# Two tables for the experts' scattered sums instead of one, and another order of the first transposes

**Profile.** The page is one execution under the profiler, slowest core; times in us unless marked ns, Lnnn a source line. Parts: engine busy times, 40 slices in busy tenths (PEclk is TensorE's granted clock), DMA queues, the critical chain, the costliest instruction groups (busy, mean ns, idle before and its releaser), DMA issues.

```text
span 981.3 us, 20818 instructions
## 1 busy us (share of the span) xinstructions
PE 860.2 (88%) x7579; PEld 628.1 (64%) x7579; DVE 466.2 (48%) x1252; ACT 273.1 (28%) x521; POOL 170.8 (17%) x178
## 2 busy tenths in 40 slices
PE   3799999999998999999888988898898888889880
PEld 2699999999997987346545545554554555555440
DVE  2656889899968474623223232322323232222224
ACT  4644444443284120012112112211211121111122
POOL 2000000000000001022123232323232232222210
PEclk9899999999999989999989999998999899999995
DMA  9975558878876249679999999999999999999932
GB/s 332 304 237 152 176 176 291 270 256 308 275 272 227 80 185 403 221 291 343 368 394 394 382 390 398 400 391 395 395 396 388 398 390 380 403 392 389 374 141 94
DMA packets 99843, 305.55 MB, mean 311 GB/s; under 512 B 11459, under 2 KB 51459, under 8 KB 74796
## 3 DMA queue, kind: packets, MB, share of 16 engines
q1 hardware_dynamic: 87275, 281.63, 76.0%
q0 software_dynamic: 12016, 21.78, 8.4%
q10 hardware_dynamic: 499, 1.40, 0.4%
HBM read 301.86 MB, written 21.97 MB: 330 GB/s over the span
## 4 chain that ended last, share of the span: by engine, by line
PE 45%; DMA 41%; issue 5%; DVE 5%; ACT 1%; SPq 1%; POOLq 0%; POOL 0%; ACTq 0%; DVEq 0%
PE psum L765 25%; DMA wexp<-in_e_up 24%; DMA y_even<-mT,scatter_row 13%; PE psum L1040 5%; PE psum L769 3%; PE psum L1037 3%; PE psum L784 2%; PE psum L1079 2%; DMA wexp<-in_ada_w 1%; DMA wexp<-in_w_in 1%; PE psum L952 1%; DMA xn<-h_table,idx 1%; PE psum L1007 1%; DVE wexp_r L1467 1%; PE psum L1042 1%
## 5 line engine op out<-in xcount | busy, mean ns | idle before, releaser
L765 PE MATMUL psum<-xn_r,wexp_r 128*128 128x264 f32 x1024 | 192.2, 288 | 3.2 <-DVE wexp_r L1467 2.4
L765 PEld LDWEIGHTS psum<-xn_r,wexp_r 128*128 128x128 f32 x1024 | 160.9, 190 | 4.6 <-DVE wexp_r L1467 3.8
L689 POOL DMA_INDIRECT y_even<-mT,scatter_row x64 | 92.6, 1446 | 386.4 <-DMA y_even<-mT,scatter_row 102.2
L1040 PE MATMUL psum<-wexp,mid 128*128 128x512 f32 x304 | 143.0, 617 | 13.3 <-DMA wexp<-in_e_up 12.5
L765 PE MATMUL psum<-hT_r,wexp_r 128*128 128x264 f32 x512 | 146.0, 285 | 0.0
L1885 DVE SCALAR_TENSOR_TENSOR hT<-psum,gcol,hT 128x256 f32<-128x256 f32 (+1 forms) x64 | 26.7, 417 | 222.0 <-ACT hT L1374 213.8
L1467 DVE TENSOR_TENSOR wexp_r<-wexp,wexp_r 128x1024 fp32r<-128x1024 f32 x88 | 106.3, 1217 | 23.6 <-ACT wexp_r L1218 23.5
L1218 ACT ACTIVATE wexp_r<-wexp 128x1024 fp32r<-128x1024 f32 x88 | 92.2, 1054 | 51.6 <-PE psum L765 41.4
L1040 PEld LDWEIGHTS psum<-wexp,mid 128*128 128x128 f32 x304 | 56.6, 196 | 76.0 <-issue 74.9
L765 PEld LDWEIGHTS psum<-hT_r,wexp_r 128*128 128x128 f32 x512 | 97.5, 190 | 0.1
L1037 PE MATMUL psum<-wexp,mid 128*32 128x128 f32 x1920 | 75.6, 301 | 24.1 <-DMA wexp<-in_e_up 24.0
(11 more groups left out here) (294 smaller groups left out, 1067.8 us busy)
## 6 DMA issues: line engine op xcount, KB each, us to landing
wexp<-in_e_gate SPq DMA_DIRECT2D x64, 1024.0 KB
wexp<-in_e_up SPq DMA_DIRECT2D x64, 1024.0 KB
wexp<-in_e_down SPq DMA_DIRECT2D x64, 1024.0 KB
wexp<-in_w_in SPq DMA_DIRECT2D x32, 1024.0 KB, 6.3
mid<-in_ada_w SPq DMA_DIRECT2D x8, 2048.0 KB, 9.7
wexp<-in_ada_w SPq DMA_DIRECT2D x4, 2048.0 KB, 20.3
wexp<-in_w_branch SPq DMA_DIRECT2D x8, 1024.0 KB, 6.0
wexp<-in_w_out SPq DMA_DIRECT2D x4, 1024.0 KB, 5.7
```

What stands on the lines that cost most here:

```text
L689: g.indirect_dma_start(out=y_even, out_offset=bass.IndirectOffsetOnAxis(ap=scatter_row[0:n, j, :].bitcast(mybir.dt.uint32), axis=0), in_=y ...
L765: last = mm(out, a[x], b[y], start=start and x == y == 0, stop=stop and x == 1)
L1040: last = mm(psum[:, j % 2, :].rearrange("p (a f) -> p a f", a=2), x[:, k, :], w[:, k], start=(k == 0), stop=(k == KT - 1))
```

**Old kernel.**

| | us |
|---|---|
| median of 3 runs | 983.04 (981.66 to 984.06) |
| profiled execution | 983.04, span 981.3 |
| TensorE busy with matmuls | 860.2 (88%) |
| VectorE, ScalarE, GpSimd busy | 466.2, 273.1, 170.8 |
| scatter issues on GpSimd, 64 | 92.6 |

**Reference program.**

```python
mod = (silu(c) @ ada_w + ada_b)                      # six parts: shift, scale, gate, twice
h = rmsnorm(x, norm1_g) * (1 + scale1) + shift1
x = x + gate1 * token_mixer(h, ...)                  # w_in, four branches, w_out
h = rmsnorm(x, norm2_g) * (1 + scale2) + shift2
# 64 SwiGLU experts, the 8 best of each row, and a shared expert
routed = einsum('nef,efd->nd', silu(hg) * hu * gates[:, :, None], e_down)
x = x + gate2 * (routed + shared)
y = rmsnorm(x, final_g)                              # the output
```

**Patch.** Jobs at odd places of a body add to a second table, `y_odd`, which is also zeroed beforehand; each table has its own semaphore, and a scatter waits only for the last one into its own table. At the end the even table is loaded when its last scatter is done, multiplied and added on VectorE, all three tiles, and then the odd one: two tiles on VectorE and the tile of the samples on GpSimd. The final tiles go in the order 0, 1, 2 instead of 2, 0, 1. At the start TensorE turns the parameters and x before the first product with `ada_w`, not behind it, and VectorE copies the parameters before it normalises x.

```diff
-    out = ["cT", ("ada", 0)] + [("hT", k) for k in range(KT)]
-    out += ["prow0", ("ada", 1), ("modT", 0), ...
+    out = ["cT", "prow0"] + [("hT", k) for k in range(KT)]
+    out += [("ada", 0), ("ada", 1), ("modT", 0), ...
...
-        fin_y = wexp[:, 1, 0:3 * D].rearrange("p (t d) -> p t d", t=3)
+        fin_y = wexp[:, 1, :].rearrange("p (a t d) -> p a t d", a=2, t=3)
...
-            for table in (y_even,):
+            for table in (y_even, y_odd):
...
+            sp.wait_ge(S["down_done"], 2 * (NE - 2))
+            sp.wait_ge(scattered[0], 16 * (NE // 2))
+            for t, (t0, n) in enumerate(TILES):
+                sp.dma_start(fin_y[0:n, 0, t], y_even[t0:t0 + n]).then_inc(S["even_load"], 16)
             sp.wait_ge(S["down_done"], 2 * NE)
             extra_passes(sp, extra)
             sp.wait_ge(S["moe_done"], 1)
-            sp.wait_ge(S["scattered"], 16 * NE)
-            for t in FINAL_ORDER:
+            for t in (2, 0, 1):
                 t0, n = TILES[t]
-                sp.dma_start(fin_y[0:n, t], y_even[t0:t0 + n]).then_inc(fin_ld[t], 16)
+                sp.dma_start(fin_y[0:n, 1, t], y_odd[t0:t0 + n]).then_inc(fin_ld[t], 16)
...
             def scatter(i, j):
-                need(pool, S["scattered"], 16 * e)
+                need(pool, scattered[j % 2], 16 * (2 * i + j // 2))
...
-                g.indirect_dma_start(out=y_even, ...
+                g.indirect_dma_start(out=(y_even, y_odd)[j % 2], ...
...
# GpSimd, at the end
+            t, n = 2, NS
+            pool.wait_ge(fin_ld[t], 16)
+            link(g.tensor_tensor(out=fin_y[0:n, 1, t], in0=fin_y[0:n, 1, t], in1=rows_of(3, t, n, 0, D), op=ALU.mult))
+            pool.wait_ge(S["even_taken"], 3)
+            g.tensor_tensor(out=x_sb[0:n, t, :], in0=x_sb[0:n, t, :], in1=fin_y[0:n, 1, t], op=ALU.add).then_inc(S["fin_samples"], 1)
...
# TensorE, at the start
-            ada(0)
+            pe.wait_ge(S["ld_prow"], 7 * 16)
+            out = claim("prow0")
+            ...
             pe.wait_ge(S["x_norm"], 3)
             for k in range(KT):
                 ...
-            pe.wait_ge(S["ld_prow"], 7 * 16)
-            out = claim("prow0")
-            ...
+            ada(0)
             ada(1)
...
# VectorE, at the end
+            ve.wait_ge(S["even_load"], 3 * 16)
+            for t, (t0, n) in enumerate(TILES):
+                link(V.tensor_tensor(fin_y[0:n, 0, t], fin_y[0:n, 0, t], rows_of(3, t, n, 0, D), ALU.mult))
+                V.tensor_tensor(x_sb[0:n, t, :], x_sb[0:n, t, :], fin_y[0:n, 0, t], ALU.add).then_inc(S["even_taken"], 1)
             extra_passes(ve, extra, shift_smaller)
-            for t in FINAL_ORDER:
+            for t in range(2):
                 ve.wait_ge(fin_ld[t], 16)
-                link(V.tensor_tensor(fin_y[0:n, t], ...
+                link(V.tensor_tensor(fin_y[0:n, 1, t], ...
```

More of the change, by code:

```diff
@@ L57 @@
 MIX_ORDER = (2, 0, 1)
-FINAL_ORDER = (2, 0, 1)
 X2_AT = {t: MIX_JOBS.index((t, 1)) + 1 for t in MIX_ORDER}
@@ L63, in jobs_of_mixer @@
 def jobs_of_mixer():
-    out = ["cT", ("ada", 0)] + [("hT", k) for k in range(KT)]
-    out += ["prow0", ("ada", 1), ("modT", 0), ("ada", 2), ("modT", 1), ("modT", 2), ("ada", 3), ("modT", 3)]
+    out = ["cT", "prow0"] + [("hT", k) for k in range(KT)]
+    out += [("ada", 0), ("ada", 1), ("modT", 0), ("ada", 2), ("modT", 1), ("modT", 2), ("ada", 3), ("modT", 3)]
     for kind, j in BLOCKS:
@@ L326, in bass_decoder_step @@
         names = """cnt_ready ld_c ya_ready v_stored row_out rows_spread sh_load ld_mod2 consts tables_zero x2_sq
-                   sh_down_load h2_stored up_done down_done shared_done x_xt x_w moe_done
+                   sh_down_load h2_stored up_done down_done shared_done x_xt x_w even_load moe_done
                    fin_ready out_done pool_chain ld_stage wg_masked states_done w_hi w_lo h2_ready
                    lst_ready xt_done dma_may_go scatter_row_ready ys_act ys_dve x2_ready
-                   ld_fin x_idx x_gat x_y x_sc scattered st_stored c_silu
+                   ld_fin x_idx x_gat x_y x_sc even_taken fin_samples st_stored c_silu
                    x_norm h_split v_ready ws_ready ld_param pooled_ready g2_rows dconv_ready sq_ready
@@ L339, in bass_decoder_step @@
         gathered = [sem(f"gathered{b}") for b in range(UNROLL)]
+        scattered = [sem(f"scattered{b}") for b in range(2)]
         gu_full = [sem(f"gu_full{s}") for s in range(UNROLL)]
@@ L573, in _ @@
             sp.wait_ge(S["moe_done"], 1)
-            sp.wait_ge(S["scattered"], 16 * NE)
-            for t in FINAL_ORDER:
+            for t in (2, 0, 1):
                 t0, n = TILES[t]
-                sp.dma_start(fin_y[0:n, t], y_even[t0:t0 + n]).then_inc(fin_ld[t], 16)
-            for m, t in enumerate(FINAL_ORDER):
-                t0, n = TILES[t]
-                sp.wait_ge(S["fin_ready"], m + 1)
+                sp.dma_start(fin_y[0:n, 1, t], y_odd[t0:t0 + n]).then_inc(fin_ld[t], 16)
+            for t, (t0, n) in enumerate(TILES):
+                sp.wait_ge(S["fin_ready"], t + 1)
                 dst = y_sample[:, 0, :] if t == 2 else y_prompt[0, t0:t0 + n, :]
@@ L664, in _ @@
             pool.wait_ge(S["h2_stored"], 3 * 16)
-            pool.wait_ge(S["tables_zero"], 2 * 16)
+            pool.wait_ge(S["tables_zero"], 4 * 16)
             last_token = pool.alloc_register("last_token")
@@ L688, in scatter @@
                 n = rows_used(i, j)
-                g.indirect_dma_start(out=y_even, out_offset=bass.IndirectOffsetOnAxis(ap=scatter_row[0:n, j, :].bitcast(mybir.dt.uint32), axis=0),
+                g.indirect_dma_start(out=(y_even, y_odd)[j % 2], out_offset=bass.IndirectOffsetOnAxis(ap=scatter_row[0:n, j, :].bitcast(mybir.dt.uint32), axis=0),
                                      in_=y_rows[0:n, j % 2, :], in_offset=None,
-                                     bounds_check=last_token, oob_is_err=False, compute_op=ALU.add).then_inc(S["scattered"], 16)
+                                     bounds_check=last_token, oob_is_err=False, compute_op=ALU.add).then_inc(scattered[j % 2], 16)
             await_full(pool, ("h2T", MIX_ORDER[-1], 1))
@@ L713, in _ @@
             scatter(NE // UNROLL - 1, UNROLL - 1)
-            def all_scattered():
-                pool.wait_ge(S["scattered"], 16 * NE)
+            pool.wait_ge(scattered[0], 16 * (NE // 2))
+            pool.wait_ge(scattered[1], 16 * (NE // 2))
             def extra(r, e, n):
@@ L725, in extra @@
                 pool.sem_inc(S["dma_may_go"], 1)
-                g.indirect_dma_start(out=y_even, out_offset=bass.IndirectOffsetOnAxis(ap=idx[:, 0, 0:1].bitcast(mybir.dt.uint32), axis=0),
+                g.indirect_dma_start(out=y_odd, out_offset=bass.IndirectOffsetOnAxis(ap=idx[:, 0, 0:1].bitcast(mybir.dt.uint32), axis=0),
                                      in_=y_rows[:, 0, :], in_offset=None,
@@ L729, in extra @@
                 pool.wait_ge(S["x_sc"], 16 * n + 16)
-            extra_passes(pool, extra, all_scattered)
+            extra_passes(pool, extra)
             pool.sem_inc(S["moe_done"], 1)
-            all_scattered()
+            t, n = 2, NS
[3 more added lines that the diff above has]
+            g.tensor_tensor(out=x_sb[0:n, t, :], in0=x_sb[0:n, t, :], in1=fin_y[0:n, 1, t], op=ALU.add).then_inc(S["fin_samples"], 1)
             pool.wait_ge(S["states_done"], 3 * 16)
@@ L793, in turn_mod @@
                 full(last, ("modT", j))
-            ada(0)
+            pe.wait_ge(S["ld_prow"], 7 * 16)
+            out = claim("prow0")
+            for c in range(CT):
+                last = turn(out[:, c * NPROW:(c + 1) * NPROW], prow[:, c * P:(c + 1) * P], NPROW)
+            full(last, "prow0")
             pe.wait_ge(S["x_norm"], 3)
@@ L801, in _ @@
                 full(last, ("hT", k))
-            pe.wait_ge(S["ld_prow"], 7 * 16)
-            out = claim("prow0")
-            for c in range(CT):
-                last = turn(out[:, c * NPROW:(c + 1) * NPROW], prow[:, c * P:(c + 1) * P], NPROW)
-            full(last, "prow0")
+            ada(0)
             ada(1)
@@ L1379, in y_out @@
                 ac.wait_ge(S["down_done"], 2 * e + 1)
-                need(ac, S["scattered"], 16 * (e - 1))
+                need(ac, scattered[j % 2], 16 * (2 * i + j // 2))
                 if n == QUARTER:
@@ L1415, in extra @@
                 F(actT[:, 0], psum[:, 2, 0:2 * P].rearrange("p (h c) -> p h c", h=2), ACT.Copy).then_inc(S["x_actT"], 1)
+            F(sqrt_first[:], epsc[:], ACT.Sqrt)
             extra_passes(ac, extra)
[L1418 to L1421, removed]
+            for t, (t0, n) in enumerate(TILES):
+                if t == 2:
+                    ac.wait_ge(S["fin_samples"], 1)
+                else:
+                    ac.wait_ge(S["fin_red"], t + 1)
                 link(F(xn[0:n, t, :], x_sb[0:n, t, :], ACT.Square, accum_out=st[0:n, t, 0:1]))
@@ L1503, in h_samples @@
```

(24 more changed lines are left out.)

**Estimate beforehand.** The prediction took full DMA engines to bound the loop (no change) and VectorE's five tile additions to set the end. Sum: 983.0 + 1.3 (end) - 0.3 (start) = 984.0 us, range 980.3 to 987.0.

**After the run.** Run time went up by 1.1%.

The changed kernel takes 992.80 us (median of 4 runs, 992.67 to 993.37); the kernel before took 983.14 us beside it. The ratio is 1.0108, 95% interval 1.0092 to 1.0124: 9.7 us slower. The profiled execution took 995.08 us (span 993.3), 2.3 us above the median; of ten recorded runs of this kernel three took 995.08 to 995.78 and the others 992.67 to 993.37.

The account below looks back on a forecast made before the run.

Parts of the forecast that it names:

- The loop gains nothing from scatters that need not wait for each other: Expert loop: a scatter waits only for the one two jobs back; the same weights and rows still move, so nothing gained.
- full DMA engines: Expert loop: DMA share 1.02 at 395 GB/s between 600 and 700 us, given as why freer scatters gain nothing.
- The last scatter starts earlier, but this is hidden: End: it starts near 958.8, lands some 2 to 3 us earlier; the odd table is there long before VectorE reaches it.
- VectorE starts on the even table 2.5 us after its last scatter has landed, 8.3 us after that copy: End: scatter landed at 960.66, 2.5 us estimated for loading a full tile, so VectorE starts near 963.2.
- Five pairs of multiplication and addition at 2.45 us, against three: End, VectorE: three even and two odd tiles at 2.45 us each, last addition ending at 975.4 instead of 974.08.
- The end gets 1.3 us longer: End: last addition at 975.4 instead of 974.08, the steps behind it keeping their 7.2 us; 1.3 us later.
- The strongest way to slower: End: even load done only near 965, after both scatters; additions end at 977.2, time 986.1 us; chance of slower 0.23.
- The start gains 0 to 1 us: Start: transposes of x move into the wait for the first modulation weights; gain 0 to 1 us, taken as 0.3.
- The fourth product with `ada_w` waits for its weights, which the new order doesn't bring sooner: Start: fourth modulation product still starts at 32.57 us after 1.81 idle, read as a wait for its weights.

**Why the prediction was wrong.**

The forecast was 984.0 us, no change that counts; measured were 992.8, 9.7 us slower than before. The main cause is the longer end, the stretch from VectorE's copy of the 63rd job's rows (the last rows that go to the even table) to the end of the span: 34.5 us instead of 26.4 in the trace. Of these 8.0 us the two further pairs of multiplication and addition on VectorE are 4.9, and two additions that take 3.24 us instead of 1.23 beside GpSimd are 4.0; 0.9 is gained, as VectorE starts 0.5 us sooner after that copy and the steps behind its last addition are 0.3 shorter. With only the start put back as it was, the kernel still took 989.94 us against 982.94, 7.0 us slower. The second cause is the start: the kernel before with only the new order of the start took 986.82 us, 3.9 us slower. The two add up to 10.9 us, which agrees with the 9.7 within their intervals (4.9 to 10.6 and 2.4 to 5.0).

- **The loop gains nothing from scatters that need not wait for each other: right as far as the runs can tell.** Those waits, 102.2 us in all, vanished, but from the first scatter to that copy the loop took 536.1 us, and 536.0 in a run with one table and only the new start. The kernel before took 537.7 us in its one profiled execution, and four more runs with two tables took 535.1 to 536.7, so a gain of a microsecond or two isn't excluded. The reason given, full DMA engines, fits a DMA share of 1.02 before and after; no run changed the traffic.
- **The last scatter starts earlier, but this is hidden: right.** It started 2.4 us after the one before it instead of 5.2, and VectorE reached the odd table only at 979.46, without a wait, 12.3 us after its loads had been issued.
- **VectorE starts on the even table 2.5 us after its last scatter has landed, 8.3 us after that copy: mis-sized, it was 11.4.** The 2.5 us were an estimate for one full tile of 128 rows. Such a tile took 4.1 us from issue to landing in the kernel before (median of two), and the changed kernel waits for all three loads at once, 5.4 us from the first issue. With a semaphore for each tile, the small one first, VectorE started 8.15 us after the copy and the time was 990.75 us. The term missed 3.1 us; how much of it is the slower tile and how much the joint wait, no run separates.
- **Five pairs of multiplication and addition at 2.45 us, against three: right in number, wrong in price.** The two further pairs are 4.9 us. But the sum put at nothing that the two operations that went to GpSimd work beside VectorE: two of VectorE's additions took 3.24 us instead of 1.23, 4.0 us together. With GpSimd's two operations given to VectorE, all of its additions took at most 1.23 us and the end was 32.0 us long instead of 34.5, with two instructions more on VectorE (991.64 us).
- **The end gets 1.3 us longer: wrong by these two terms.** With 3.1 for VectorE's late start and 4.0 for the slow additions it is 8.4 us, less 0.3 in the steps behind the last addition (6.9 us instead of 7.2); the trace shows 8.0. The strongest way to slower that the forecast named, the even load getting through only when both scatters are done (986.1 us), isn't what was seen: with a semaphore for each tile the first even tile was there at 964.68, before both scatters were done and SyncE issued the odd loads (965.04).
- **The start gains 0 to 1 us: wrong in sign.** The forecast asked when the modulation weights arrive, and not when the parameters do, which the new order puts ahead of everything. The last of these small loads, 4 KB issued at 7.24, landed at 17.95; in the kernel before TensorE took them up only at 24.08. Normalising x went from 12.45 to 19.12, the issue of the `w_in` loads, which wait for the first product with `ada_w`, from 19.71 to 31.46, and the mixer from 39.04 to 46.31. With only the parameters put behind the first product, x still ahead of it, the kernel took 989.88 us, as much as with the whole start put back (989.94).
- **The fourth product with `ada_w` waits for its weights, which the new order doesn't bring sooner: not so in the changed kernel,** where it ran at 37.80 with no wait of its own, because everything ahead of it had become late. With the parameters behind the first product it started at 32.60, as in the kernel before (32.57): turning x early brings it no sooner. The profile doesn't name what it waits for there.

**What to carry to other kernels.**

Moving work into an idle stretch moves its inputs' deadlines too: ask for every operand, above all the small ones, when it lands and what stands behind it in each engine's order. Splitting an accumulator to free a chain of waits pays only if that chain sets the time: here 102.2 us of such waits went and the loop got no shorter that shows, and the second half must be added at the end, where nothing hides it. Work handed to GpSimd beside VectorE is free only if VectorE's own instructions don't lengthen (here two went from 1.23 to 3.24 us), and one semaphore for three loads starts the work with the last of them.

**What was unexpected of the hardware.**

- VectorE and GpSimd held each other up by whole instructions. GpSimd's multiplication on 8 rows ended at 970.70 + 2.98 = 973.68, and VectorE's addition, started at 971.52, ended 1.08 us behind that, as if it had begun there. GpSimd's addition, started at 979.67, ended 2.18 us after VectorE's multiplication had (980.69), and VectorE's next addition ended 1.09 us behind it. That GpSimd was held too is read from these times; no run has its two operations with VectorE idle. The Trainium skill, "SBUF — State Buffer", section "Who interferes with whom", says that a VectorE instruction with two SBUF inputs and a GpSimd instruction that reads SBUF contend, that the port pair they share is an exclusive lock, and that the order of issue decides who blocks. The trace agrees: 3.24 us beside GpSimd, 1.23 us without it.
- The last of seven small loads with one semaphore, 4 KB, took 10.7 us to land (10.64 in the run with the new start alone), issued by ScalarE while SyncE's 2 MB loads of weights kept the DMA share at 1.04 and 363 GB/s between 7 and 18 us. The seven are 80 KB together. The kernel before moved them as late, which shows only where something waits for them: ScalarE's queue had 50 packets between 10 and 18 us (48 in the kernel before), beside 1474 of SyncE's queue. The Trainium skill, "DMA: Bandwidth & Descriptors", section "Queues, rings and completion order", says that each DMA engine takes turns between the queue rows that have work, packet by packet. The trace agrees in that the small loads were served all along beside the other queue, not behind it; why only 50 packets came through in 8 us, no run here shows.
